# The head of the last memory value unit moved between the transposes of the attention's probabilities, and one chunk moved ahead of the attention's values

## The edit

Piece 12 (the head of the second `w_cv` unit) goes from behind the turned sums to between the first and the second turn of the probabilities. Piece 13 (the unit's first chunk) goes from behind the values to piece 12's old place. Pieces 14 and 15 stay. Only TensorE's order of instructions is changed.

```diff
     for n, h in enumerate(HEAD_ORDER):
+        if n == 1:
+            tensor_mem_piece(k, pe, 12)
         m = h if h < A_HEADS else A_HEADS + 2 * (h - A_HEADS)
         u = k.use(("p_turn", h), 4 + n % 4)
         pe.wait_ge(k.emptied[u.b], u.n - 1)
...
     mm.then_inc(pe.up(k.filled[u.b]), 1)
-    tensor_mem_piece(k, pe, 12)
+    tensor_mem_piece(k, pe, 13)
     pe.wait_ge(*k.uses["p_turn", HEAD_ORDER[-2]].emptied)
     pe.wait_ge(*k.uses["p_turn", HEAD_ORDER[-1]].emptied)
...
             mm.then_inc(pe.up(k.filled[u.b]), 1)
-    for n in (13, 14, 15):
+    for n in (14, 15):
         tensor_mem_piece(k, pe, n)
```

## What the kernel has to compute

```python
# self-attention, the two kinds (bias, mask, scale inside logits)
p = softmax(logits);  out_a = p @ v_a                       # 8 heads of 64
p = softmax(logits);  out_b = (p[0] - lam * p[1]) @ v_b     # 4 heads of 128
# cross-attention on the memory, used later
m = rms_norm(mem, mem_g)
k = m @ wk
v = m @ wv        # 256 x 1024 times 1024 x 1024
...
```

## The kernel as it stood

| what | value |
|---|---|
| median of 3 runs | 1375.17 us (1374.55 to 1376.5) |
| the profiled execution, its time | 1375.18 us |
| its span in the trace | 1373.5 us |
| mean granted clock of TensorE, share of full speed | 0.981 |
| TensorE matmul busy | 1301.0 us, 95% |
| VectorE busy | 543.8 us, 40% |
| ScalarE busy | 450.9 us, 33% |
| chain that ended last, TensorE's share | 89% |

### Its profile

One profiled execution on the slowest core, in us unless ns is written; L12 is line 12 of the kernel. 1 busy time (PEld: TensorE's weight loads), 2 busy tenths in 40 slices (PEclk: granted clock), 3 DMA queues, 4 the chain that ended last, 5 costly groups with the idle time before them and its releaser, 6 DMA issues.

```text
span 1373.5 us, 19361 instructions
## 1 busy us (share of the span) xinstructions
PE 1301.0 (95%) x7577; PEld 815.6 (59%) x7578; DVE 543.8 (40%) x943; ACT 450.9 (33%) x732; POOL 25.2 (2%) x60
## 2 busy tenths in 40 slices
PE   6999898899999999899998898999999999999995
PEld 4676676767777887678865455454444444544442
DVE  3425743365444546654656325122222222222222
ACT  3425533344544445554552121011111111111111
POOL 0000000010000000000000000000000000000000
PEclk9999999999999999999999998999999999999998
DMA  9873233256997646456510293599999999999990
GB/s 330 264 284 123 92 123 124 91 188 222 317 314 230 224 155 213 160 177 207 173 57 0 74 366 145 194 390 414 413 408 400 412 411 409 411 411 412 410 408 34
DMA packets 113389, 349.84 MB, mean 255 GB/s; under 512 B 6285, under 2 KB 33411, under 8 KB 105008
## 3 DMA queue, kind: packets, MB, share of 16 engines
q1 hardware_dynamic: 110920, 343.91, 67.0%
q10 hardware_dynamic: 2408, 5.11, 1.0%
HBM read 347.93 MB, written 1.07 MB: 254 GB/s over the span
## 4 chain that ended last, share of the span: by engine, by line
PE 89%; DVE 6%; ACT 2%; issue 1%; DMA 1%; ACTq 0%; POOL 0%; POOLq 0%; DVEq 0%; SPq 0%
PE bank L1363 16%; PE bank L853 11%; PE bank L855 10%; PE bank L854 10%; PE bank L1378 8%; PE bank L817 5%; PE bank L1386 3%; PE bank L1347 2%; PE bank L1178 2%; PE bank L1387 2%; PE bank L1348 2%; PE bank L883 2%; PE bank L833 2%; PE bank L1355 1%; PE bank L781 1%; PE bank L1235 1%
## 5 line engine op out<-in xcount | busy, mean ns | idle before, releaser
L2131 DVE TENSOR_TENSOR weights_low<-weights,ffn_split_weights_high 128x1024 fp32r<-128x1024 f32 x76 | 92.8, 1225 | 105.4 <-ACT ffn_split_weights_high L1639 105.4
L1363 PE MATMUL bank<-work,mem_t 128*32 128x512 f32 (+1 forms) x992 | 113.2, 594 | 0.0
L1363 PE MATMUL bank<-weights,mem_t 128*32 128x512 f32 (+1 forms) x992 | 113.2, 594 | 0.0
L1639 ACT ACTIVATE ffn_split_weights_high<-weights 128x1024 fp32r<-128x1024 f32 x76 | 80.2, 1058 | 90.3 <-PE bank L855 89.7
L2670 DVE TENSOR_TENSOR result_low<-bank,result 128x512 fp32r<-128x512 f32 x64 | 44.3, 692 | 126.0 <-ACT result L1946 126.0
L1923 ACT ACTIVATE work<-bank 128x256 f32<-128x256 f32 x32 | 12.3, 384 | 233.7 <-PE bank L1363 233.7
L2664 DVE SCALAR_TENSOR_TENSOR work<-work,small,bank 128x256 f32<-128x256 f32 x32 | 15.4, 481 | 176.4 <-ACT work L1923 176.4
L2131 DVE TENSOR_TENSOR weights_low<-weights,lat_split_weights_high 128x1024 fp32r<-128x1024 f32 x43 | 52.5, 1225 | 56.0 <-ACT lat_split_weights_high L1639 56.0
L1946 ACT ACTIVATE result<-bank 128x512 fp32r<-128x512 f32 x64 | 38.2, 597 | 109.4 <-PE bank L1378 109.4
L1363 PEld LDWEIGHTS bank<-work,mem_t 128*32 128x32 f32 (+1 forms) x992 | 31.9, 111 | 67.1 <-issue 66.8
L1363 PEld LDWEIGHTS bank<-weights,mem_t 128*32 128x32 f32 (+1 forms) x992 | 31.9, 111 | 67.1 <-issue 66.8
(11 more groups left out here) (400 smaller groups left out, 2395.9 us busy)
## 6 DMA issues: line engine op xcount, KB each, us to landing
work<-in_w_expert_gu SPq DMA_DIRECT2D x32, 2048.0 KB, 11.9
weights<-in_w_expert_gu SPq DMA_DIRECT2D x32, 2048.0 KB, 12.4
weights<-in_w_in SPq DMA_DIRECT2D x40, 1024.0 KB, 5.2
work<-in_w_expert_down SPq DMA_DIRECT2D x32, 1024.0 KB, 11.0
side_slot<-in_w_expert_down SPq DMA_DIRECT2D x32, 1024.0 KB, 8.8
side_slot<-in_w_ada SPq DMA_DIRECT2D x12, 2048.0 KB, 8.7
weights<-in_w_gate SPq DMA_DIRECT2D x22, 512.0 KB, 4.7
weights<-in_w_up SPq DMA_DIRECT2D x22, 512.0 KB, 5.6
```

The source lines that it names most:

```text
L1363: mm = e.matmul(k.bank[b][lo:hi, :], k.gathered[s][:, x, lo:hi], k.gu[s][:, own * k.KD + x, :], start=(x == 0), stop=(x == k.KD - 1))
L1639: act.e.activation(u.split.weights_high[:, chunk.at:chunk.at + STEP, :], k.slots[u.slot][:, c:c + STEP, :], ACT.Copy).then_inc(act.up(S["w ...
L2131: dve.e.tensor_tensor(low, k.slots[u.slot][:, c:c + STEP, :], high, ALU.subtract).then_inc(dve.up(S["weights_low"]), 1)
```

## On the chip

The kernel needs nearly the same time, 0.22% less.

The changed kernel took 1372.23 us (median of 18 runs, 1370.47 to 1376.76) against 1375.33 us before (18 runs, 1374.13 to 1376.92): a ratio of 0.9978, with a 95% interval of 0.9971 to 0.9986. That is 3.1 us less. The profiled execution of the changed kernel took 1374.41 us with a span of 1372.7 us: it lies towards the upper end of its 18 runs, and its span is only 0.8 us shorter than before. So the trace has to answer two questions: what was gained where the change acts, and where that gain went later in this execution.

A forecast was written before the change was run, and what follows sets the result against it. The prediction took TensorE to bound the kernel where the change acts, except in waits for VectorE among the probabilities' turns. It took 3.54 + 0.5 = 4.0 us off 1375.2, giving 1371.2 us, range 1368.8 to 1373.4.

The forecast's parts named there:

- the main term: On TensorE's row behind the turned sums: the head's 3.54 us disappear, while the third and later turns keep their times.
- The head fits into the gap: Before the second turn: the 3.54 us head starts in the 3.15 us wait; that turn runs some half a microsecond late.
- The chunk that takes the head's old place only changes the order: Before attention's values: 12 matmuls, about 2.8 us, already on TensorE's path; values end about 0.7 us sooner.
- The two chunks left behind the values: After attention's values: 5.6 us of chunks plus the first tile's transposes cover VectorE's normalisation; no new wait above 0.3 us.
- The clock adds 0.5 us: At the 24 transposes of 5.08 us: busier TensorE may keep its clock up, saving 0.5 us, between nothing and about 1.7.
- The rival: Over chunk and attention's values: later low clock takes back the head's gain, about 1375.3 us; chance of within 0.2%: 0.20.

## Afterwards

### Why the prediction was right in the main term, and where it missed

The kernel took 3.1 us less, where the prediction's sum was 4.0. The main cause is shown: the head of the last value unit (eight plain fp32 matmuls), 3.54 us of TensorE work that stood in a row without a gap, now runs inside a wait of 3.15 us which TensorE had anyway for VectorE's bias adds. That wait stood between the first and the second turn, a turn being the transposes of one head's probabilities. Between the first turn of the probabilities and the transposes of the mixed rows (attention's normalised result) the kernel became 3.41 us shorter (33.41 to 30.00 us), and 3.43 us in a second trace. With the head moved alone that stretch became 2.85 us shorter and the kernel took 1372.1 us against 1375.4; with only the unit's first chunk (12 matmuls) moved in front of attention's values it was 0.49 us longer, from a lower clock ahead of the chunk, and the kernel took 1375.76 us; with an unused copy of the head in the gap, and the head left where it was, it was 33.43 us and the kernel took 1375.85 us.

- *The head fits into the gap, and the second turn runs half a microsecond late without consequence.* Right, though the second turn was only 0.13 us late; the third kept its time, 5.94 us after the first. The head (3.54 us) is a little longer than the wait (3.15 us); that did no harm because the third turn's own wait, 1.70 us before, lay behind it. What decides here is when the next turn can start that VectorE holds back, not the length of the single gap. The Trainium skill (PSUM — Partial Sum Buffer, section "Engine vs sequencer instructions") states that matmuls start and complete in program order; the trace agrees, as TensorE stood still for 3.15 us before the change while a head that needed nothing from VectorE was waiting further on in its program.
- *The chunk that takes the head's old place only changes the order.* Half right. Moved alone, it brought nothing. But once the head had left its place behind the turned sums (the small matmuls that follow the last turn), something had to stand there: without the chunk the values waited 0.44 us for VectorE to read the turned sums out of the bank that they share, and the stretch was 0.56 us longer than with it. The sum took the head's full length as gain without saying that it depended on this.
- *The two chunks left behind the values, and the first transposes, cover the normalisation of attention's result, with no new wait above 0.3 us.* Right: VectorE's last multiplication of that result starts at 186.01 and TensorE's first transposes at 186.25, without a wait in the row.
- *The clock adds 0.5 us, between nothing and 1.7.* This term was mis-sized, and with it the sum of 4.0 us: from the first turn to the turned sums there were 12.96 us after the change and 13.08 before, a gain of 0.12 us, and to the work behind these sums 13.47 and 13.45, a loss of 0.02 us. In the second trace of the change the two were 13.11 and 13.48 us, and with the unused copy of the head in the gap the whole stretch was 0.02 us longer. So the clock brought nothing here. The turns that got the higher clock were those that wait for VectorE; the low clock then covered the last ones.
- *The rival, that the low clock comes later, over the chunk and the values, and takes back what the head gained.* It did not happen there: in both traces of the change the low stretch (3.4 us, against 6.8 us before) ended with the turned sums.

What the prediction left out is what comes behind attention: its sum carried the local gain to the end as it stood. In the first trace of the change 1.7 us of the lead were lost by 267 us and 4.3 us by the end, with the granted clock at 0.50 in three places where it had been 1.00, and for 6.8 us instead of 3.4 in a fourth (at 554 us), where the same eight matmuls took 6.06 us instead of 5.37. In the second trace, of the same kernel, two of the three and the longer fourth were not there and 0.6 us were lost. The waits at these places did not become longer. At one of these places at least, a low stretch needs no gain from the head's move: behind the wait of 1.93 us before the cross-attention's values, where the change lost 1.38 us in one trace and nothing in the other, the kernel with only the chunk moved and the one with an unused copy of the head took 10.14 and 10.19 us for the same matmuls, against 7.17 us in the one trace of the kernel before.

The runs without a trace give no sign that the changed kernel loses more in this way on average. The mean granted clock of a whole execution was 0.981 in the median of 28 runs of the changed kernel and 0.979 in the median of 31 runs of the kernel before. It goes with the time: the six of the 28 with a clock of 0.978 or less took 1373.4 to 1377.6 us, the 16 with 0.981 or more 1370.1 to 1373.3 us. Whether a traced execution lost 4.3 or 0.6 us was thus luck as far as these runs show, and so is a part of how near the total came to the forecast. Whether the low stretches and the different start (the first turn came 1.69 us earlier than before in one trace and 0.55 us later in the other) make up the whole spread is not shown. Why the clock falls at the same wait in one execution and not in another stays open. So does the exact size of the gain in the total: the two medians lie 3.1 and 2.4 us under theirs, and an interval of 0.9972 to 0.9999 does not separate that from 3.4.

### What to carry to other kernels

A wait on the busiest engine is worth as much as the independent work that can be put into it, and one can size the work by the next event that the engine must wait for, not by the one gap: here 3.54 us of work went into a gap of 3.15 us, and 1.64 us of the next wait were still left. Before crediting a higher clock, look at whether the work that would get it waits for another engine: here the granted clock of a stretch rose from 0.90 to 0.95 and its length stayed at 33.4 us. When a piece is taken away from its place, ask what short wait it had been covering there (0.44 us here), and put something else in.

### What the runs showed of the hardware that was not expected

TensorE's clock at one and the same place is not a property of the program. Behind the same wait of 1.93 us, the same 32 matmuls took 7.17 us in one trace of the changed kernel (granted clock 1.00) and 8.55 us in another (0.51 at their start); the kernel before had 7.17 us, and three variants of it, with the head alone moved, the chunk alone moved, or an unused copy of the head added, had 10.10, 10.14 and 10.19 us. The Trainium skill (TensorE: Matmul & The Clock Gate, section "HAM oscillation — how this bites in real kernels") describes waits between bursts of matmuls after which the next burst starts at the low clock; these traces agree where it happened, and show that with the same wait of 1.93 us it need not. Comparing two kernels that differ by 0.2% from one trace each would have given 0.8 us here, and from another 2.3 us; the window from a fixed event to a fixed event gave 3.41 and 3.43.
